# Two contraction tiles taken in turn in the four block products with sums of x

## The chip, the cores and the metric

The kernel runs on one core of one Trainium2 chip. The metric is device time in microseconds. Three runs of the kernel before gave 2202.29, 2205.82 and 2205.59 us; their median is 2205.59 us.

## The reference

One inference step of a two-layer decoder trunk, for a prompt of 512 tokens and 8 sample tokens that share the weights, all in float32:

```python
for layer in range(2):
    x = x + 0.5 * swiglu(rms_norm(x, norm_ffn1[layer]), ffn1_w_in[layer], ffn1_w_out[layer])
    # layer 0: retention heads and state-space heads; layer 1: latent attention
    x = x + mixer(rms_norm(x, norm_mix[layer]))
    x = x + 0.5 * swiglu(rms_norm(x, norm_ffn2[layer]), ffn2_w_in[layer], ffn2_w_out[layer])
y = rms_norm(x, final_norm_w)

def swiglu(h, w_in, w_out):
    gate, up = jnp.split(h @ w_in, 2, axis=-1)
    return (jax.nn.silu(gate) * up) @ w_out
```

The model width is 1024, the inner width of each of the four feed-forward blocks 2816. The change touches the product `h @ w_in` of these blocks only. The outputs also hold the recurrent states and the new cache rows of the mixers, which the change does not touch.

## The kernel before

The 520 tokens lie along the free axis, in two halves of 260 columns (`TH`); the features lie on the 128 partitions, in 8 tiles of x. Every float32 operand is split into two fp32r parts, a high and a low one (`XH`, `XL` for x; `WH`, `WL` for weights), and a product of two float32 tiles is made of three matmuls: high weights by high x, high weights by low x, low weights by high x.

A feed-forward block makes its inner width in 22 groups of 128 gate and 128 up rows. Five groups per block use the plain helper `gemm` (L396): for each contraction tile and each of the two output rows it issues six matmuls, the three part products on both column halves. The halves run first, second for high by high, then second, first for high by low, then first, second for low by high. The output products of the blocks use `gemm` too.

The other 17 groups (`S_GROUPS`) use `strassen` (L430), a scheme with seven block products instead of eight. With four blocks that makes 68 such steps in the program. One step is 7 products of 12 matmuls, each with 128x128 weights and a 260-column operand, on three PSUM banks. In issue order they are:

- product 1 (bank `xb`): a weight chunk of the ring by tiles of x,
- product 5 (`yb`): weight sums by sums of x, `tsum(0)`,
- product 6 (`xb`): weight sums by sums of x, `tsum(1)`,
- product 2 (`zb`): a weight chunk by tiles of x,
- product 7 (`xb`): a weight chunk by sums of x, `tsum(2)`,
- product 3 (`yb`): weight sums by tiles of x,
- product 4 (`xb`): a weight chunk by sums of x, `tsum(3)`.

(The numbers of products 7, 2 and 4 are only names here.) Each product contracts over four tiles `kp` and issues the three part products of one tile before it goes to the next tile (`product`, L455). The two users of plain x, `block(0, 0)` and `block(1, 0)`, read the first column half of four tiles; `block(1, 1)` reads the second half of four tiles. The sums of x (`TMH`, `TML`) are stored two contraction tiles to a row, side by side: an even `kp` lies in columns 0 to 259 of a row, an odd `kp` in columns 260 to 519 of the same row. A row is 576 floats long, 2304 bytes, which is a multiple of 64; 260 floats are 1040 bytes, which is 16 more than a multiple of 64.

The order of the work is written out by hand for every engine, with semaphores. PE waits before a product for the split weights (`w_split`, or `s_low` for weight sums), before product 6 and product 7 for copies of a bank that ScalarE makes (`copied`), and before product 4 for an addition of VectorE (`evicted`, raised at L877). The semaphore increments of a product hang on its last matmul. Weight chunks come through a ring of four slots that SP's queue loads, ScalarE rounds (L387) and VectorE completes (L393).

Of the kernel before, what the change touches and what calls it, by code (L numbers as in the profile page):

```python
# [18 lines left out]
P = 128  # L19
# [5 lines left out]
TH = T // 2  # L25
# [108 lines left out]
def make_plan(phases):  # L134
    plan = Plan()
    for ph in phases:
        if ph in FFNS:
            ffn_steps(plan, ph)
        elif ph == "hyb":
            hyb_steps(plan)  # L140
        else:
            mla_steps(plan)
    plan.step("final stats")
    while len(plan.chunks) % R:
        plan.chunks.append(("pad", False, False))
    for _ in range(R):
        plan.chunks.append(("pad", False, False))
    return plan
# [91 lines left out]
def program(nc, io, phases=PHASES):  # L240

    plan = make_plan(phases)
# [53 lines left out]
    PS = nc.alloc_psum_tensor("psum", [P, 8, 512], F32)  # L296
# [6 lines left out]
    w_used = sem("w_used")  # L303
    acc_full = [sem(f"acc_full{i}") for i in range(2)]
# [17 lines left out]
    product_done, copied = sem("product_5_6_3_done"), sem("product_1_5_6_copied")  # L322
    evicted = sem("up_half_gate_added_scaled")

    def bank0(step):
        return 4 * plan.set_of[step]
# [19 lines left out]
    def acquire(pe, step, i=None):  # L346

        n = plan.turn_of[step]
        if n:
            pe.wait_ge(acc_free[plan.set_of[step]], n if i is None else n + i)  # L350
# [71 lines left out]
    def s_index(step):  # L422

        return len(S_GROUPS) * ffn_index[step[0]] + S_GROUPS.index(step[2])
# [5 lines left out]
    def strassen(pe, step):  # L430


        acquire(pe, step)
        n, b0, j = plan.first[step], bank0(step), s_index(step)
        zb, yb, xb = b0, b0 + 1, b0 + 2

        def ring(c):
            pe.wait_ge(w_split, n + c + 1)
            return WH[:, (n + c) % R, :], WL[:, (n + c) % R, :]

        def sums(s):
            pe.wait_ge(s_low, 3 * j + s + 1)
            return SMH[:, s, :], SML[:, s, :]

        def block(r, half):
            cols = slice(half * TH, (half + 1) * TH)
            return lambda kp: (XH[:, 2 * kp + r, cols], XL[:, 2 * kp + r, cols])

        def tsum(t):
            if step[2] == S_GROUPS[0]:  # L450
                pe.wait_ge(x_summed, 12 * ffn_index[step[0]] + 8 + t + 1)
            cols = lambda kp: slice(kp % 2 * TH, (kp % 2 + 1) * TH)
            return lambda kp: (TMH[:, t, kp // 2, cols(kp)], TML[:, t, kp // 2, cols(kp)])

        def product(bank, w, rhs, fresh):  # L455
            for kp in range(4):
                wh, wl = (v[:, kp * P:(kp + 1) * P] for v in w)
                xh, xl = rhs(kp)
                nc.tensor.matmul(PS[:, bank, 0:TH], wh, xh, start=fresh and kp == 0, stop=False, skip_group_check=True)  # L459
                nc.tensor.matmul(PS[:, bank, 0:TH], wh, xl, start=False, stop=False, skip_group_check=True)  # L460
                mm = nc.tensor.matmul(PS[:, bank, 0:TH], wl, xh, start=False, stop=kp == 3, skip_group_check=True)  # L461
            return mm

        product(xb, ring(0), block(0, 0), True).then_inc(w_used, 1)
        product(yb, sums(0), tsum(0), True).then_inc(product_done, 1)
        pe.wait_ge(copied, 3 * j + 1)
        product(xb, sums(1), tsum(1), False).then_inc(product_done, 1)
        product(zb, ring(1), block(1, 0), True).then_inc(w_used, 1)
        pe.wait_ge(copied, 3 * j + 3)
        product(xb, ring(2), tsum(2), False).then_inc(w_used, 1)  # L470
        product(yb, sums(2), block(1, 1), False).then_inc(product_done, 1)
        pe.wait_ge(evicted, 3 * j + 1)
        product(xb, ring(3), tsum(3), False).then_inc(acc_full[plan.set_of[step]], 1)

    def x_rhs(k):
        return XH[:, k, :], XL[:, k, :]
# [99 lines left out]
    def _(pe):  # L576
# [8 lines left out]
        def pe_steps(steps):  # L585
            for step in steps:
                f = step[0]
                if kind(step) == "P":
                    gemm(pe, step, 2, KD, x_rhs)
                elif kind(step) == "S":  # L590
                    strassen(pe, step)
                else:
                    lo, hi = SECTIONS[section_of(step)]
                    t0, n0 = hidden_tile(lo), KF * ffn_index[f] + lo
                    gemm(pe, step, 2, hi - lo, lambda k: (HH[:, t0 + k, :], HL[:, t0 + k, :]),
                         before_k=(lambda k: pe.wait_ge(hl_done, n0 + k + 1)) if step[2] == 0 else None)
# [2670 lines left out]
```

## Time and profile before

| | |
|---|---|
| median of three runs | 2205.59 us |
| profiled execution | 2208.71 us, span 2207.0 us |
| PE (matmul) | 2157.6 us busy, 18666 matmuls |
| PEld (weight load) | 2076.0 us busy, 18666 loads |
| VectorE | 1583.4 us |
| ScalarE | 1035.6 us |
| GpSimd | 171.3 us |
| mean granted clock of TensorE | 0.994 |

The span is the time from the first to the last instruction of the profiled execution. A matmul's recorded duration overlaps the next matmul's, so the cost of one matmul in a dense stretch is the distance from its start to the next start; the timeline gives starts to 0.01 us. PEld runs beside PE. The line of a matmul is that of its issue in the code: L415 for `gemm`, and L459, L460, L461 for high by high, high by low and low by high in `product`.

### The profile page before, as it was taken

To read this page: it belongs to the slowest core of one execution; us is meant where nothing else is said; L and a number is where in the kernel's file an instruction comes from. 1 tells how busy PE (TensorE), PEld (TensorE's weight loads), DVE (VectorE), ACT (ScalarE), POOL (GpSimd) and SP (SyncE) were. 2 spreads that over 40 slices of the span, in tenths; PEclk is the share of its full clock that TensorE was granted. 3 is DMA by queue.
4 is the path that set the end of the run, shared out by engine and by line. 5 is a ranking of instruction groups with operands and counts; after the bars stand their busy time and mean duration, and the time that the engine had idled before them with its cause. 6 is when DMAs were issued, how large, how long until landed. Compare 5 with 4: busy or idle time off the path is not lost.

```text
span 2207.0 us, 47374 instructions
## 1 busy us (share of the span) xinstructions
PE 2157.6 (98%) x18666; PEld 2076.0 (94%) x18666; DVE 1583.4 (72%) x2534; ACT 1035.6 (47%) x1861; POOL 171.3 (8%) x243
## 2 busy tenths in 40 slices
PE   9999999999999999999999999999999989999997
PEld 8999999998888999999999999999986679999997
DVE  6888776787436557878768788876557747788875
ACT  6444444552324435444436444444346535445443
POOL 0000002022100010000001000002114511000001
PEclk9999999999999999999999999999999999999999
DMA  4333333233333323333332333333447823333333
GB/s 142 96 110 97 106 101 98 85 103 97 122 125 106 96 87 96 97 107 95 106 101 87 96 92 115 96 98 103 154 149 237 277 83 96 101 92 115 92 101 106
DMA packets 117639, 246.28 MB, mean 112 GB/s; under 512 B 15104, under 2 KB 15376, under 8 KB 116096
## 3 DMA queue, kind: packets, MB, share of 16 engines
q1 hardware_dynamic: 103248, 188.86, 28.4%
q0 software_dynamic: 14048, 54.49, 7.2%
q8 instruction: 148, 2.42, 0.4%
q14 instruction: 51, 0.42, 0.1%
q10 hardware_dynamic: 144, 0.09, 0.0%
HBM read 233.11 MB, written 9.95 MB: 110 GB/s over the span
## 4 chain that ended last, share of the span: by engine, by line
PE 86%; DVE 8%; ACT 3%; issue 1%; DMA 1%; SPq 0%; DVEq 0%; ACTq 0%
PE psum L415 49%; PE psum L460 10%; PE psum L459 10%; PE psum L461 10%; DVE w_low L393 2%; PE psum L2711 1%; PE psum L2726 1%; PE psum L1518 1%; DMA w_raw<-in_weights_dram 1%; DVE conv_sum L1948 1%; PE psum L2798 1%; ACT w_high L387 1%; DVE probs_by_key L3138 1%; PE psum L2696 1%; PE psum L2756 0%
## 5 line engine op out<-in xcount | busy, mean ns | idle before, releaser
L393 DVE TENSOR_TENSOR w_low<-w_raw,w_high 128x512 fp32r<-128x512 f32 x703 | 498.0, 719 | 295.2 <-ACT w_high L387 292.8
L387 ACT ACTIVATE w_high<-w_raw 128x512 fp32r<-128x512 f32 x703 | 433.2, 624 | 321.6 <-PE psum L415 222.2
L415 PE MATMUL psum<-x_high,w_high 128*128 128x260 f32 x1664 | 338.9, 285 | 10.0 <-DVE x_low L840 4.2
L415 PE MATMUL psum<-x_high,w_low 128*128 128x260 f32 x1664 | 334.8, 283 | 0.0
L415 PE MATMUL psum<-x_low,w_high 128*128 128x260 f32 x1664 | 329.1, 279 | 0.0
L415 PE MATMUL psum<-hidden_high,w_low 128*128 128x260 f32 x1408 | 283.4, 283 | 0.0
L415 PE MATMUL psum<-hidden_high,w_high 128*128 128x260 f32 x1408 | 283.2, 282 | 0.0
L415 PE MATMUL psum<-hidden_low,w_high 128*128 128x260 f32 x1408 | 278.0, 278 | 0.0
L415 PEld LDWEIGHTS psum<-x_high,w_high 128*128 128x128 f32 x1664 | 256.1, 188 | 17.2 <-DVE x_low L840 6.2
L415 PEld LDWEIGHTS psum<-x_low,w_high 128*128 128x128 f32 x1664 | 259.3, 188 | 0.0
L415 PEld LDWEIGHTS psum<-x_high,w_low 128*128 128x128 f32 x1664 | 253.4, 188 | 0.0
L415 PEld LDWEIGHTS psum<-hidden_low,w_high 128*128 128x128 f32 x1408 | 219.6, 188 | 0.0
L415 PEld LDWEIGHTS psum<-hidden_high,w_high 128*128 128x128 f32 x1408 | 216.6, 188 | 0.0
L415 PEld LDWEIGHTS psum<-hidden_high,w_low 128*128 128x128 f32 x1408 | 214.3, 188 | 0.0
L701 ACT ACTIVATE w_sums_high<-w_sums 128x512 fp32r<-128x512 f32 x204 | 129.0, 632 | 169.8 <-DVE w_sums L958 125.8
L459 PE MATMUL psum<-x_sums_high,w_high 128*128 128x260 f32 x544 | 153.2, 282 | 2.0 <-DVE gate_up L877 1.9
L461 PE MATMUL psum<-x_sums_high,w_sums_low 128*128 128x260 f32 x544 | 153.7, 282 | 0.0
L461 PE MATMUL psum<-x_sums_high,w_low 128*128 128x260 f32 x544 | 153.6, 282 | 0.0
L460 PE MATMUL psum<-x_sums_low,w_sums_high 128*128 128x260 f32 x544 | 153.3, 282 | 0.0
L460 PE MATMUL psum<-x_sums_low,w_high 128*128 128x260 f32 x544 | 153.3, 282 | 0.0
L460 PE MATMUL psum<-x_low,w_high 128*128 128x260 f32 x544 | 153.1, 281 | 0.0
L461 PE MATMUL psum<-x_high,w_low 128*128 128x260 f32 x544 | 152.8, 281 | 0.0
(440 smaller groups left out, 4360.2 us busy)
## 6 DMA issues: line engine op xcount, KB each, us to landing
w_raw<-in_weights_dram SPq DMA_DIRECT2D x704, 256.0 KB, 2.7
cache_pages<-in_cache_pages_dram POOLq DMA_DIRECT2D x128, 272.0 KB, 4.3
ret_sample_state<-in_state_ret_dram POOLq DMA_DIRECT2D x2, 2048.0 KB, 8.2
out_ret_s_dram<-ret_sample_state POOLq DMA_DIRECT2D x2, 2048.0 KB, 6.6
out_y_dram<-residual SPq DMA_DIRECT2D x8, 260.0 KB, 2.2
ssm_sample_state<-in_state_ssm_dram POOLq DMA_DIRECT2D x2, 1024.0 KB, 5.4
out_ssm_s_dram<-ssm_sample_state POOLq DMA_DIRECT2D x2, 1024.0 KB, 4.8
residual<-in_x_dram SPq DMA_DIRECT2D x3, 520.0 KB, 8.0
```

The source lines that it names most:

```text
L387: nc.scalar.activation(WH[:, slot, :], WRAW[:, slot, :], ACT.Copy).then_inc(w_high, 1)
L393: nc.vector.tensor_tensor(WL[:, slot, :], WRAW[:, slot, :], WH[:, slot, :].bitcast(F32), ALU.subtract).then_inc(w_split, 1)
L415: mm = nc.tensor.matmul(PS[:, b0 + 2 * m + half, 0:cols], w, x[:, half * cols:(half + 1) * cols], start=start, stop=stop)
L459: nc.tensor.matmul(PS[:, bank, 0:TH], wh, xh, start=fresh and kp == 0, stop=False, skip_group_check=True)
L460: nc.tensor.matmul(PS[:, bank, 0:TH], wh, xl, start=False, stop=False, skip_group_check=True)
L461: mm = nc.tensor.matmul(PS[:, bank, 0:TH], wl, xh, start=False, stop=kp == 3, skip_group_check=True)
L701: nc.scalar.activation(SMH[:, s, :], SR[:, (0, 1, 1)[s], :], ACT.Copy).then_inc(s_high, 1)
L1518: nc.tensor.matmul(PS[:, b + m, jt * P:NP_], VTOK[:, jt, m * P:(m + 1) * P], ST[:, soff[jt]:soff[jt] + n], start=jt == 0, stop=jt == NTT - 1)
L1948: ins = nc.vector.scalar_tensor_tensor(CACC[:, m, 0:NP_], cr[:, k:k + NP_], w[k], CACC[:, m, 0:NP_], ALU.mult, ALU.add)
L2696: mm = nc.tensor.matmul(PS[:, b + tt, :], k, w, start=st, stop=sp_)
L2711: nc.tensor.matmul(PS[:, b + bank, col:col + n], Q[:, h, it * P:n], KTT[:, h, 0:n], start=True, stop=False)
L2726: mm = nc.tensor.matmul(out[64 * g:64 * g + 64, col:col + n * P], V[:, jt, (2 * m + g) * VD:(2 * m + g + 1) * VD], PT[g][:, at_:at_ + n * ...
```

## The change

A new function `paired_product` takes the contraction tiles in pairs, 0 with 1 and 2 with 3. For a pair it issues high by high on the one and then on the other tile, then high by low on the one and the other, then low by high on the one and the other. The four products whose x operand is a sum of x use it; the other three still use `product`. The matmuls, their operands, banks, waits and semaphore increments are the same; only the order of the 12 matmuls in these four products differs.

```diff
+        def paired_product(bank, w, rhs, fresh):
+            for p in range(2):
+                blocks = [(v[:, kp * P:(kp + 1) * P], x) for v, i in ((w[0], 0), (w[0], 1), (w[1], 0))
+                          for kp, x in ((kp, rhs(kp)[i]) for kp in (2 * p, 2 * p + 1))]
+                for n, (wt, x) in enumerate(blocks):
+                    mm = nc.tensor.matmul(PS[:, bank, 0:TH], wt, x, start=fresh and p == 0 and n == 0,
+                                          stop=p == 1 and n == 5, skip_group_check=True)
+            return mm
+
...
-        product(yb, sums(0), tsum(0), True).then_inc(product_done, 1)
+        paired_product(yb, sums(0), tsum(0), True).then_inc(product_done, 1)
         pe.wait_ge(copied, 3 * j + 1)
-        product(xb, sums(1), tsum(1), False).then_inc(product_done, 1)
+        paired_product(xb, sums(1), tsum(1), False).then_inc(product_done, 1)
         product(zb, ring(1), block(1, 0), True).then_inc(w_used, 1)
         pe.wait_ge(copied, 3 * j + 3)
-        product(xb, ring(2), tsum(2), False).then_inc(w_used, 1)
+        paired_product(xb, ring(2), tsum(2), False).then_inc(w_used, 1)
         product(yb, sums(2), block(1, 1), False).then_inc(product_done, 1)
         pe.wait_ge(evicted, 3 * j + 1)
-        product(xb, ring(3), tsum(3), False).then_inc(acc_full[plan.set_of[step]], 1)
+        paired_product(xb, ring(3), tsum(3), False).then_inc(acc_full[plan.set_of[step]], 1)
```

## Rows read from the trace of the kernel before

**Rows 1.** The page, parts 1 and 4: busy times, and the chain by engine.

```profile
PE 2157.6 (98%) x18666; PEld 2076.0 (94%) x18666; DVE 1583.4 (72%) x2534; ACT 1035.6 (47%) x1861; POOL 171.3 (8%) x243
...
PE 86%; DVE 8%; ACT 3%; issue 1%; DMA 1%; SPq 0%; DVEq 0%; ACTq 0%
```

**Rows 2.** Line L459: count of one form, and what its idle time ended on.

```profile
L459 PE MATMUL psum<-x_sums_high,w_sums_high x544: 277/280/283, 59.4 to 2155.7; 128*128 128x260 f32 x182
...
  DVE gate_up L877: 4.8, 7
```

**Rows 3.** Busy times in a stretch with one strassen step (us, PE, PEld, DVE, ACT, POOL, clock).

```profile
57.90:68.00 10.10, 10.10 (x88) 10.10 (x87) 8.25 (x14) 4.97 (x10) 0.00 (x0) 1.00 0.48 131
```

**Rows 4.** Timeline of PE, last strassen step (start us, duration us): products by their tiles.

```profile
2151.74 0.28 PE L459 MATMUL psum<-x_high,w_high 128*128 128x260 f32 x1
...
2153.16 0.28 PE L459 MATMUL psum<-x_sums_high,w_sums_high 128*128 128x260 f32 x1
...
2153.52 0.28 PE L459 MATMUL psum<-x_sums_high,w_sums_high 128*128 128x260 f32 x1
...
2153.88 0.28 PE L459 MATMUL psum<-x_sums_high,w_sums_high 128*128 128x260 f32 x1
...
2154.24 0.28 PE L459 MATMUL psum<-x_sums_high,w_sums_high 128*128 128x260 f32 x1
...
2154.60 0.28 PE L459 MATMUL psum<-x_sums_high,w_sums_high 128*128 128x260 f32 x1
...
2154.95 0.28 PE L459 MATMUL psum<-x_sums_high,w_sums_high 128*128 128x260 f32 x1
...
2155.31 0.28 PE L459 MATMUL psum<-x_sums_high,w_sums_high 128*128 128x260 f32 x1
...
2155.66 0.28 PE L459 MATMUL psum<-x_sums_high,w_sums_high 128*128 128x260 f32 x1
...
2156.02 0.28 PE L459 MATMUL psum<-x_high,w_high 128*128 128x260 f32 x1
...
2157.44 0.28 PE L459 MATMUL psum<-x_sums_high,w_high 128*128 128x260 f32 x1
...
2158.88 0.28 PE L459 MATMUL psum<-x_high,w_sums_high 128*128 128x260 f32 x1
...
2160.30 0.28 PE L459 MATMUL psum<-x_sums_high,w_high 128*128 128x260 f32 x1
...
2161.72 0.40 PE L415 MATMUL psum<-hidden_high,w_high 128*128 128x260 f32 x2
```

**Rows 5.** The same view, first strassen step: one tile of product 5, and two product starts.

```profile
59.41 0.28 PE L459 MATMUL psum<-x_sums_high,w_sums_high 128*128 128x260 f32 x1
59.53 0.28 PE L460 MATMUL psum<-x_sums_low,w_sums_high 128*128 128x260 f32 x1
59.65 0.28 PE L461 MATMUL psum<-x_sums_high,w_sums_low 128*128 128x260 f32 x1
59.77 0.28 PE L459 MATMUL psum<-x_sums_high,w_sums_high 128*128 128x260 f32 x1
...
60.85 0.28 PE L459 MATMUL psum<-x_sums_high,w_sums_high 128*128 128x260 f32 x1
...
62.27 0.28 PE L459 MATMUL psum<-x_high,w_high 128*128 128x260 f32 x1
```

**Rows 6.** The chain in order of time, after the first strassen step: start us, us, matmuls.

```profile
68.14 11.41 PE psum L415 x96
```

**Rows 7.** Line L460: the weight loads of the second matmul on a tile.

```profile
L460 PEld LDWEIGHTS psum<-x_sums_low,w_sums_high x544: 187/188/189, 59.4 to 2155.7; 128*128 128x128 f32 x182
```

**Rows 8.** Line L461: the weight loads of the third.

```profile
L461 PEld LDWEIGHTS psum<-x_sums_high,w_sums_low x544: 187/188/188, 59.5 to 2155.8; 128*128 128x128 f32 x182
```

## The prediction

> **What bounds the kernel now.** I read the page's busy times and chain first, then the waits of the changed lines, then the starts of matmuls in the timeline. PE is busy 98% of the span and the chain that ends last runs through PE for 86% of it [rows 1], so a change in PE's pace moves the end nearly one to one where PE does not wait. In a stretch that holds one strassen step it does not: 10.10 us of 10.10, at a granted clock of 1.00 (2.4 GHz), while VectorE has 8.25 and ScalarE 4.97 us of work [rows 3]. In the whole program the first line of the products found its engine idle for 4.8 us in 7 places, all on the addition that product 4 waits for [rows 2]. Of the step's engines PE is the bound.
>
> What a matmul costs there is the distance between starts, not its duration: 0.28 us each, but 0.12 us apart [rows 5]. A `gemm` stretch shows the pace better: 96 matmuls of the same shape in 11.41 us, 118.9 ns each [rows 6].
>
> **What the changed part costs now.** 544 matmuls of one form, in two products of four tiles, make 68 steps [rows 2]. The four products with sums of x run, in the last step, from 2153.16 to 2154.60, to 2156.02, from 2157.44 to 2158.88 and from 2160.30 to 2161.72: 1.44, 1.42, 1.44 and 1.42 us, together 5.72 us [rows 4]. The first step has 1.44 and 1.42 us for the first two as well, 2094 us earlier [rows 5]. So the pace repeats, and 68 x 5.72 = 389 us of the profiled 2208.71 us lie in 3264 matmuls whose order changes.
>
> **What the change removes and adds.** No matmul, load, wait or increment is added or removed. The waits before a product cover its whole weight chunk, and the increments hang on its last matmul, which is the same one. Nothing is moved past another engine's or queue's work: SP's and POOL's queues see the same events. What may differ is the distance between starts, and it can differ in two ways.
>
> First, weights. Before, the first two matmuls on a tile use the same high weights one after the other; after, no two neighbours share weights. The trace has as many loads as matmuls, 18666 each [rows 1]; the load before the second matmul takes 188 ns [rows 7], as does the one before the third [rows 8], which brings other weights. The starts go 59.41, 59.53, 59.65, 59.77, each 0.12 us on, whether the weights repeat or not [rows 5]. So I take 0 for the lost repetition; 0.01 us of rounding bounds it at 10 ns for each of 16 tiles a step, 68 x 16 x 10 ns = +10.9 us, and from the other side at the same with a minus. The Trainium skill ("TensorE: Matmul & The Clock Gate", Part 2, "Step-by-step: what each phase is for") says that weights typically stay put over many matmuls and are loaded once for all of them. By that rule the old order would have had a load to save per tile and the new one would not; at the page's 128/1.2, an estimated 107 ns, 1088 more exposed loads would be +116 us. The equal counts above speak against it here.
>
> Second, the x operand. The old order stays three matmuls on one tile: first half, first, first, second, second, second (of a stored row). The new order goes first, second, first, second throughout, two addresses 1040 bytes apart. That the pace depends on this the rows do show, by a little:
> - Product 1 reads first halves only: 2151.74 to 2153.16, 1.42 us. Product 3 reads second halves only: 2158.88 to 2160.30, 1.42 us [rows 4]. Neither half is slow.
> - In product 6, which changes half at each tile, tiles in the first half take 0.35 us (2154.60 to 2154.95, 2155.31 to 2155.66), tiles in the second 0.36 us [rows 4]. In product 5 all four take 0.36 us (2153.16, 2153.52, 2153.88, 2154.24, 2154.60).
> - `gemm` runs first, second, second, first, first, second and so changes half four times in six matmuls, against two in six in the old products and six in six in the new. Its pace is 118.9 ns, 1.426 us for 12 matmuls [rows 6].
>
> No row shows halves in strict turn, so this is the one unknown. The value is that of the nearest row, `gemm`: its halves change most often, its tiles too lie side by side in a row. 4 x 1.426 = 5.705 us a step in place of 5.72: -0.015 us, over 68 steps -1.0 us. Below, every tile could run at product 6's fast tiles: 0.35 x 4 = 1.40 us a product, 5.60 us a step, -0.12 x 68 = -8.2 us. Above, a price per change of half: product 5, with four changes (three within, one on leaving), takes 0.02 us more than the products that never change, 5 ns a change; twelve changes make 1.48 us a product, 5.92 us a step, +0.20 x 68 = +13.6 us. Product 6 has as many changes and takes 1.42 us, so the mean price is 2.5 ns: 1.45 us, 5.80 us a step, +5.4 us.
>
> **The sum.** 2208.71 - 1.0 = 2207.7 us on the profiled execution, which stands 3.1 us above the median of the runs. On the median: 2205.6 - 1.0 = 2204.6 us. Nothing becomes late next: 0.015 us a step cannot bring out VectorE, which has 1.85 us of slack in the stretch of rows 3, and product 4's wait follows from the end of product 7 through VectorE's addition with the unchanged product 3 between.
>
> **The rivals.**
> 1. Every change of half costs. The place is the distance of starts in the four products; the price 2.5 ns a change (+5.4 us, 2211 us), up to 5 ns (+13.6 us, 2219 us). It decides as slower from 2.2 ns on (5.68 + 48 x 0.0022 = 5.785 us a step, +4.4 us over all). For it: product 5 and product 7 are the slowest of the seven. Against: product 6 and 4 change as often at 1.42 us, and `gemm` changes more often at no more.
> 2. Strict turn puts the pace at product 6's fast tiles: -8.2 us, 2197.4 us. For it: these tiles are among the shortest, and they come right after a change of half. Against: a slow tile follows each time, and no product in the rows is under 1.42 us.
> 3. All products settle at product 5's steady 0.36 us a tile: 1.44 x 4 = 5.76, +0.04 x 68 = +2.7 us, 2208.3 us.
> 4. All settle at the 1.42 us of the products that keep to one half: 5.68, -2.7 us, 2202.9 us.
> 5. The repeated weights did save something that the rounding hides: up to +10.9 us, 2216 us. The equal loads speak against it.
> 6. The order on the chip is not the one written, PE taking matmuls otherwise than issued: no change, 2205.6 us. The timeline has them in order of issue, so I give it nothing.
>
> **How the numbers follow.** The forecast has 0.50, rival 1 0.10, rival 2 0.15, rival 3 0.14, rival 4 0.10, rival 5 0.01. A measurement of this kernel can tell about 0.2%, 4.4 us. The forecast and rivals 3 and 4 lie inside that, 0.74; rival 2 outside on the fast side, rivals 1 and 5 on the slow side. The three runs before spread over 3.5 us, which moves about 0.05 of the inner cases out: faster 0.18, same 0.69, slower 0.13. The likeliest case and its neighbours hold 2202 to 2209 us; to leave out no more than 0.2 the range takes in most of rival 2's way down and the mean price of rival 1: 2198 to 2211 us.
>
> **What would show it.** After, the timeline of a strassen step has pairs of one line's matmuls in the four products, and their starts tell the case: 1.42 to 1.43 us from product to product for the forecast, 1.40 for rival 2, 1.44 for rival 3, 1.45 or more for rival 1. Products 1, 2 and 3 should keep their 1.42 us, the count of loads its 18666, and the idle time on the addition of VectorE its few us. A time under 2201 or over 2210 us, or a gain that lies outside these products, makes the forecast wrong.

## The result: 2.5 us slower, and where the profile after shows them

22 runs of each kernel, side by side, gave 2206.15 us before (2200.88 to 2209.56) and 2208.64 us after (2205.79 to 2213.73). The ratio is 1.0014, with a 95% interval of 1.0008 to 1.0021: slower by 1.8 to 4.6 us. The profiled execution after took 2206.76 us, with a span of 2205.1 us; it is one run, and lies under the profiled one of before, against the sign of the medians. The two traces say why: the mean distance between starts in the strassen steps, waits left out, went from 118.9 to 119.5 ns, 3.6 us over 5712 matmuls, while the waits and the time of all other matmuls happen to add up to 5.7 us less. So paces within the traces are compared here, not the two spans.

Single runs tell little. The time of a run goes with its granted clock averaged over the whole run: in the runs of the kernel before that were taken beside the experiments, 22 runs at 0.993 took 2207.5 us in the mean and 12 runs at 0.997 took 2201.2 us.

The page after, part 1 and part 4, to set beside [rows 1]:

```profile
PE 2159.1 (98%) x18666; PEld 2078.6 (94%) x18666; DVE 1585.1 (72%) x2534; ACT 1034.9 (47%) x1861; POOL 171.3 (8%) x243
...
PE 88%; DVE 7%; ACT 3%; issue 1%; DMA 0%; SPq 0%; DVEq 0%; ACTq 0%
```

The counts are the same, as forecast; so is the bound. The stretch of [rows 3] again (us, PE, PEld, DVE, ACT, POOL, clock, DMA share, GB/s):

```profile
57.90:68.00 10.10, 10.10 (x87) 10.10 (x86) 7.93 (x15) 4.81 (x10) 0.00 (x0) 1.00 0.48 149
```

PE is busy all through at a granted clock of 1.00 (2.4 GHz), the level of before. The stretch is not the same work: the first step began at 57.99 us before and at 56.89 us here, so it ends inside the stretch and some `gemm` follows, and the 87 matmuls for 88 say nothing by themselves. Line L460, `paired_product`, to set beside [rows 2, 7, 8]: the loads of the matmuls that were the second and third on a tile, the matmuls of the first, and the idle time of the line:

```profile
L460 PE MATMUL psum<-x_sums_high,w_sums_high x544: 280/282/285, 58.3 to 2153.1; 128*128 128x260 f32 x182
L460 PEld LDWEIGHTS psum<-x_sums_low,w_sums_high x544: 187/188/188, 58.4 to 2153.2; 128*128 128x128 f32 x182
...
L460 PEld LDWEIGHTS psum<-x_sums_high,w_sums_low x544: 187/188/188, 58.7 to 2153.5; 128*128 128x128 f32 x182
...
  DVE gate_up L886: 1.2, 3
```

A load takes 188 ns as before. The wait for VectorE's addition was 1.2 us in 3 places here, for 4.8 us in 7 before [rows 2]; these are single runs.

The chain of waits after (start us, us, matmuls of a line in a row), last strassen step, and the gemm stretch behind the first one, to set beside [rows 6]:

```profile
67.09 11.41 PE psum L415 x96
...
2151.00 2.88 PE psum L460 x24
...
2155.30 1.44 PE psum L460 x12
...
2158.18 1.44 PE psum L460 x12
```

The x24 are products 5 and 6: 2.88 us for 24 matmuls, 120.0 ns each; products 7 and 4 have 1.44 us for 12, again 120.0 ns. `gemm` keeps its 118.9 ns. The timeline of the same step (start us, duration us), to set beside [rows 4]:

```profile
2150.84 0.40 PE L460 MATMUL psum<-x_sums_high,w_sums_high 128*128 128x260 f32 x2
...
2153.72 0.28 PE L468 MATMUL psum<-x_high,w_high 128*128 128x260 f32 x1
...
2155.14 0.40 PE L460 MATMUL psum<-x_sums_high,w_high 128*128 128x260 f32 x2
...
2156.58 0.28 PE L468 MATMUL psum<-x_high,w_sums_high 128*128 128x260 f32 x1
...
2158.02 0.40 PE L460 MATMUL psum<-x_sums_high,w_high 128*128 128x260 f32 x2
...
2159.46 0.40 PE L415 MATMUL psum<-hidden_high,w_high 128*128 128x260 f32 x2
```

Products 5 and 6 together take 2.88 us, product 2 then 1.42, product 7 1.44, product 3 1.44 and product 4 1.44. Product 3 is not changed, reads second halves only, and had 1.42 us [rows 4].

From the starts in the trace, which are whole nanoseconds, come the paces: medians over the 68 steps, in us for 12 matmuls, in order of issue. "Step" is the sum of the seven. Medians leave out waits, and they hide it where a product has two paces (e9, e14, f1 and f2; the text gives the counts).

| kernel | 1 | 5 | 6 | 2 | 7 | 3 | 4 | step |
|---|---|---|---|---|---|---|---|---|
| before | 1.422 | 1.435 | 1.427 | 1.418 | 1.435 | 1.420 | 1.427 | 9.984 |
| after | 1.421 | 1.439 | 1.440 | 1.421 | 1.439 | 1.440 | 1.440 | 10.040 |
| e1_no_repeat | 1.421 | 1.435 | 1.427 | 1.418 | 1.435 | 1.420 | 1.427 | 9.983 |
| e2_same_half_pairs | 1.422 | 1.429 | 1.420 | 1.424 | 1.429 | 1.420 | 1.420 | 9.964 |
| e4_both_on_64 | 1.422 | 1.442 | 1.440 | 1.430 | 1.435 | 1.422 | 1.432 | 10.023 |
| e6_starts_a | 1.422 | 1.442 | 1.458 | 1.434 | 1.433 | 1.422 | 1.441 | 10.052 |
| e9_same_256 | 1.422 | 1.427 | 1.423 | 1.425 | 1.402 | 1.420 | 1.434 | 9.953 |
| e3_low_reversed | 1.422 | 1.429 | 1.438 | 1.422 | 1.433 | 1.420 | 1.433 | 9.996 |
| e5_only_7 | 1.422 | 1.435 | 1.427 | 1.418 | 1.438 | 1.440 | 1.430 | 10.010 |
| e14_one_more | 1.422 | 1.409 | 1.440 | 1.425 | 1.408 | 1.420 | 1.432 | 9.956 |
| f1_run14 | 1.425 | 1.405 | 1.403 | 1.425 | 1.408 | 1.420 | 1.440 | 9.926 |
| f2_run15 | 1.424 | 1.437 | 1.440 | 1.422 | 1.433 | 1.420 | 1.440 | 10.016 |
| f3_sums_fast | 1.422 | 1.405 | 1.403 | 1.425 | 1.408 | 1.420 | 1.428 | 9.911 |
| f4_out_fast | 1.424 | 1.405 | 1.403 | 1.425 | 1.408 | 1.420 | 1.428 | 9.913 |

The rows that are not listed agree to 1 ns with one that is: e7 and e11 with before, e10 and e13 with after, e12 with e3.

A step has become longer by 56 ns: 34 in the four products whose order changed, 20 in product 3, 2 in the others. 68 x 0.056 = 3.8 us, which the measured interval of 1.8 to 4.6 us holds.

### The profile page after: what moved, and what is told of

It reads as the page before. It is cut to its first block, busy times and chain, and to the rows that moved or that the text cites. A ratio compares the mean times of both kernels' runs of the same rounds, so it can differ in the third digit from the quotient of the medians.

```text
span 2205.1 us, 47374 instructions
## 1 busy us (share of the span) xinstructions
PE 2159.1 (98%) x18666; PEld 2078.6 (94%) x18666; DVE 1585.1 (72%) x2534; ACT 1034.9 (47%) x1861; POOL 171.3 (8%) x243
## 4 chain that ended last, share of the span: by engine, by line
PE 88%; DVE 7%; ACT 3%; issue 1%; DMA 0%; SPq 0%; DVEq 0%; ACTq 0%
PE psum L415 49%; PE psum L460 18%; PE psum L468 4%; PE psum L469 4%; PE psum L470 4%; DVE w_low L393 1%; PE psum L2720 1%; PE psum L2735 1%; PE psum L1527 1%; DVE conv_sum L1957 1%; PE psum L2807 1%; DVE probs_by_key L3147 1%; PE psum L2705 1%; PE psum L1514 0%; ACT w_high L387 0%
## 5 line engine op out<-in xcount | busy, mean ns | idle before, releaser
L415 PE MATMUL psum<-x_high,w_high 128*128 128x260 f32 x1664 | 338.9, 285 | 8.9 <-DVE x_low L849 3.1
L468 PE MATMUL psum<-x_high,w_high 128*128 128x260 f32 x544 | 152.7, 281 | 0.0
L945 DVE TENSOR_TENSOR w_sums_low<-w_sums,w_sums_high 128x512 fp32r<-128x512 f32 x204 | 136.0, 688 | 11.4 <-ACT w_sums_high L710 6.3
L676 ACT ACTIVATE silu_gate<-gate_up 128x520 f32<-128x520 f32 x88 | 56.2, 638 | 171.1 <-DVE gate_up L898 160.5
L1132 POOL TENSOR_TENSOR square_sums<-squares 128x520 f32<-128x520 f32 x6 | 7.9, 1322 | 1448.5 <-ACT squares L648 1448.5
L460 PE MATMUL psum<-x_sums_high,w_high 128*128 128x260 f32 x544 | 109.5, 283 | 0.4 <-DVE gate_up L886 0.4
```

Source lines behind the costliest of these rows:

```text
L415: mm = nc.tensor.matmul(PS[:, b0 + 2 * m + half, 0:cols], w, x[:, half * cols:(half + 1) * cols], start=start, stop=stop)
L460: mm = nc.tensor.matmul(PS[:, bank, 0:TH], wt, x, start=fresh and p == 0 and n == 0, stop=p == 1 and n == 5, skip_group_check=True)
L676: nc.scalar.activation(SGT[:, g % 2, :], GU[:, g % 2, 0, :], ACT.Silu).then_inc(silu_done, 1)
L945: nc.vector.tensor_tensor(SML[:, s, :], SR[:, (0, 1, 1)[s], :], SMH[:, s, :].bitcast(F32), ALU.subtract).then_inc(s_low, 1)
```

## The experiments

F is a matmul on the first stored half, S one on the second. "Entry" is the place where a turn F S F S begins. The diffs are cut to the lines that carry the change; helper functions and the lines that store the sums at their new places are left out.

**What is it that strict turn costs?** Theory A: the starts of the x operands. Theory B: the weights, which no longer repeat. e1_no_repeat keeps the old order of halves and takes the weights apart:

```diff
-                blocks = [... for v, i in ((w[0], 0), (w[0], 1), (w[1], 0)) for kp ... (2 * p, 2 * p + 1)]
+                blocks = [... for kp in (2 * p, 2 * p + 1) for v, i in ((w[0], 0), (w[1], 0), (w[0], 1))]
```

> Two theories of why the four changed products go from 1.435 and 1.427 us (12 matmuls) to 1.439 and 1.440 us, and the unchanged product 3 from 1.420 to 1.440 us. Theory A: the pace follows the sequence of start addresses of the x operand; strict turn of two starts 16 bytes apart modulo 64 holds every matmul at a mean of 120.0 ns, and the state carries on into product 3. Theory B: what counts is that neighbours no longer share weights. This kernel stays on one tile for three matmuls, as before, but orders them high by high, low weights by high x, high weights by low x, so no neighbours share weights. A: products 5, 6, 7, 4 as before, 1.435, 1.427, 1.435, 1.427 us, and product 3 1.420. B: 1.44 us in all four, and product 3 1.44.

The chain of e1_no_repeat, products 5 and 6 and then 7 of the first step:

```profile
58.16 2.86 PE psum L460 x24
62.44 1.43 PE psum L460 x12
```

Every product has the pace of before to 1 ns, so B falls. The one run, 2200.27 us at a mean granted clock of 0.997, is no gain: at that clock the kernel before took 2199.58 to 2203.16 us. e2_same_half_pairs keeps the turn of tiles and of weights, but pairs tiles of the same half, 0 with 2 and 1 with 3 (2304 bytes, 9 x 256, apart):

```diff
-                          for kp, x in ((kp, rhs(kp)[i]) for kp in (2 * p, 2 * p + 1))]
+                          for kp, x in ((kp, rhs(kp)[i]) for kp in (p, p + 2))]
```

> Two tiles in turn as in the change, but the pairs are tiles 0 with 2 and 1 with 3, so six matmuls read first halves and then six read second halves. Weights never repeat and two tiles alternate, but the start address changes its place modulo 64 only once within a product. A: 1.42 to 1.43 us in the four products, product 3 at 1.420; 5.70 us a step or less, so 1 to 3 us under the kernel before in all. B (turn taking and weights): 1.44 us in the four products and 1.44 in product 3, 2 to 4 us over the kernel before.

```profile
58.51 2.85 PE psum L460 x24
62.78 1.43 PE psum L460 x12
65.63 1.42 PE psum L460 x12
```

The same view, products 5 and 6, 7, 4. The products keep 1.42 to 1.43 us and product 3 its 1.420: taking tiles in turn is free, and what costs is taking the halves in turn. The time, 2206.31 us in 12 runs, is no different from the kernel before: ratio 1.0003 (0.9994 to 1.0012).

**Which property of the starts?** e4_both_on_64 moves the second half of all sums by 28 columns, so that both starts are multiples of 64 bytes (1152 bytes apart):

```diff
-            cols = lambda kp: slice(kp % 2 * TH, (kp % 2 + 1) * TH)
+            cols = lambda kp: slice(STARTS[t][kp % 2], STARTS[t][kp % 2] + TH)   # STARTS: (0, 288) for all four
```

> The change's order, but the second half of a stored row of sums starts at column 288 instead of 260, so that both halves start at multiples of 64 bytes; the two operands still alternate at a distance of 1152 bytes. The sums are rounded by two instructions instead of one for this (32 more in the program, off PE). A: the four products take what product 1 takes, 1.42 us, product 3 is back at 1.420; 2 to 3 us under the kernel before. B: 1.44 us in all, as in the changed kernel. A third theory, that alternating between two distant addresses costs by itself, also says 1.44.

Time 2207.89 us, ratio 1.0014 (1.0006 to 1.0023); the chain of its first step:

```profile
58.54 2.88 PE psum L461 x24
62.85 1.43 PE psum L461 x12
65.70 1.43 PE psum L461 x12
```

Products 5 and 6 stay at 120 ns, so starting on a multiple of 64 does not remove the cost. Products 7 and 4 came down a little, to 1.435 and 1.432 us, and product 3 is back at 1.422. e6_starts_a puts both halves 16 bytes past a multiple of 64 for product 5, 32 for product 6 and 48 for product 7, 1152 bytes apart as well.

```diff
+    STARTS = ((4, 292), (8, 296), (12, 300), (0, 296))
```

> The change's order with four placements of the two halves modulo 64 bytes, one for each of the four sums: product 5 both at 16, product 6 both at 32, product 7 both at 48, product 4 first at 0 and second at 32. A: product 5 runs at product 3's usual pace, 1.42 us; products 6 and 7 near it (1.40 to 1.43, never seen); product 4, the only one with two different starts, at 1.43 to 1.44. B: all four at 1.44 us.

Product 6 got slower still, 1.458 us for e4's 1.440, products 5 and 7 stayed within 2 ns of e4; one run took 2210.2 us. The next thought was A2, that starts equal modulo 256 bytes are free. e9_same_256 stores the tiles of products 5 and 6 1280 bytes apart, with product 7's as in the change:

```diff
+    TILES = [[0, 320, 640, 960], [1280, 1600, 1920, 2240], [2560, 2820, 3136, 3396], [3712, 3972, 4232, 4492]]
```

> The change's order with the tiles of the first two sums (products 5 and 6) stored 1280 bytes apart, five times 256, so all their starts are equal modulo 256; the third sum (product 7) as in the change, 1040 bytes from tile to tile of a pair; the fourth (product 4) packed at 1040 bytes throughout. The run with both halves on multiples of 64 kept 120.0 ns in strict turn at 1152 bytes apart, which is 128 modulo 256. Theory A2: what counts is the start modulo 256, and turns between equal starts are free: products 5 and 6 at 1.42 to 1.43 us, product 7 at 1.439. Theory C: alternating between two tiles that lie side by side costs whatever their starts: 1.44 us in all four.

The chain of e9_same_256: the first step's products 5 and 6, and 7, and product 7 of the fourth step.

```profile
58.80 2.85 PE psum L460 x24
63.07 1.40 PE psum L460 x12
...
112.92 1.44 PE psum L460 x12
```

Products 5 and 6 lost the cost, as A2 says (one run, 2200.43 us). But product 7, which is in strict turn with starts 1040 bytes apart as in the change, took 1.40 us (116.8 ns a matmul) in 52 of 68 steps and 1.44 us in 16: two paces of the same instructions. Other address bits could have done it (A3: the low parts lie 768 bytes further there), or what ran before the turn (D). e3_low_reversed takes the order F S S F F S in the four products; e10, e11 and e12 shift the low parts of the sums by 256, 512, 768 and 1024 bytes, under the order of the change, of the kernel before, and of e3.

```diff
# e3: the two tiles of the low part in the other order
-                          for kp, x in ((kp, rhs(kp)[i]) for kp in (2 * p, 2 * p + 1))]
+                          for kp, x in ((kp, rhs(kp)[i]) for kp in ((2 * p + 1, 2 * p) if i else (2 * p, 2 * p + 1)))]
# e10, e11, e12: one tile for each sum, shifted
+    TML = [at(f"x_sums_low{t}", [P, 2, ROW], TM_OFF + (4 + t) * 2 * ROW * 4 + SHIFT[t], F32R)[:, :, 0:T] for t in range(4)]
```

> The change's order, with the second tile first for the high by low matmuls: first half, second, second, first, first, second, as in gemm, whose pace is 118.9 ns. Theory A2 (sequence of starts): 1.427 us in products 5, 6, 7 and 4, and product 3 at about 1.42. Theory C (alternation of neighbouring tiles costs per change): with four changes of six instead of six, between 1.43 and 1.44 us.

> In the run with tiles 1280 bytes apart, product 7 kept the change's order and its two starts, yet ran at 1.402 us instead of 1.439; what differed there is the distance from the high part to the low part of its sums, 19200 bytes instead of 18432, 768 more. This kernel has the change's order in all four products and moves only the low parts: by 256 bytes for product 5, 512 for product 6, 768 for product 7, 1024 for product 4. Theory A3 (the pace follows the starts of the whole sequence, low parts included, by address bits above 256 too): product 7 at about 1.40 again, one or two of the others also under 1.42, the one whose shift leaves the deciding bits alone at 1.44. Theory D (product 7's pace there came from the products before it, not from the distance): 1.44 us in all four.

> The order of the kernel before (three matmuls on a tile) with the same four shifts of the low parts, 256, 512, 768 and 1024 bytes for products 5, 6, 7 and 4. Theory A3: the paces move here too, within 1.40 to 1.44 us, and not in the same places as in strict turn. Theory D: 1.435, 1.427, 1.435, 1.427 us as before.

> The order first, second, second, first, first, second (as in gemm) in the four products, with the same shifts of the low parts. Without shifts these ran at 1.429, 1.438, 1.433 and 1.433 us. Theory A3: at least one of them goes under 1.42 us. Theory D: as without shifts, within 0.005 us.

e10 has the paces of after, e11 those of before, e12 those of e3, to 1 ns in every product. A3 falls. One run each: 2206.6, 2206.79 and 2202.97 us. e3's own run took 2207.46 us, and its products 6, 7 and 4 missed the 1.427 us of A2 by 11, 6 and 6 ns. That left D: what ran before.

**Does a turn carry its pace on?** e5_only_7 has only product 7 in turn:

```diff
-        product(xb, ring(2), tsum(2), False).then_inc(w_used, 1)
+        paired_product(xb, ring(2), tsum(2), False).then_inc(w_used, 1)
```

> Only product 7 takes its tiles in turn; products 5, 6 and 4 are as before. If the held pace carries on from the end of product 7 into product 3, product 3 runs at 1.440 us here too and products 5, 6 and 4 at 1.435, 1.427 and 1.427 as before; if product 3 was slow in the changed kernel for another reason, it is at 1.420 here.

The timeline of its first step: the starts of product 7, of the unchanged product 3, and of product 4.

```profile
62.63 0.40 PE L460 MATMUL psum<-x_sums_high,w_high 128*128 128x260 f32 x2
...
64.07 0.28 PE L468 MATMUL psum<-x_high,w_sums_high 128*128 128x260 f32 x1
...
65.51 0.28 PE L468 MATMUL psum<-x_sums_high,w_high 128*128 128x260 f32 x1
```

1.44 us for product 3 as well: with the turn ahead of it every one of its gaps is 120 ns in the first step, where in the kernel before they vary from 114 to 121. (Product 2, first halves behind the slow turn of product 6 in the change, did not inherit the pace: 1.421 us.) One run took 2209.29 us. e7_gemm_turn puts `gemm` in strict turn and leaves the strassen steps as before:

```diff
-                    for half in (1, 0) if x is xl else (0, 1):
+                    for half in (0, 1):
```

> The kernel before, with gemm's high by low matmuls also in the order first half, second half, so that all six matmuls of a block take the halves in strict turn; the seven-product steps are as before. gemm has 10080 matmuls at a mean of 118.9 ns. If strict turn of these two starts holds 120.0 ns anywhere, this costs 1.1 ns each, 11 to 12 us in all (0.5%). If it is special to the sums of x, nothing changes.

Its chain, a stretch behind a strassen step and one of the same shape in a mixer:

```profile
66.86 11.52 PE psum L415 x96
...
530.98 11.23 PE psum L415 x96
```

11.52 us is 120.0 ns a matmul, 11.23 is 117.0 ns, from the same line of code; most stretches keep to one of the two from end to end. All stretches behind strassen steps got the slow one. Over all, 119.33 ns for 118.93: 10080 x 0.40 = 4.0 us, and the time is 2209.08 us, ratio 1.0019 (1.0006 to 1.0031).

**Can the entry be chosen?** A run of first halves shows a pattern of five gaps, repeated: about 117, 118, 121, 119, 118 ns. In e9's trace the turns at 1.40 us were entered from another place in this pattern than those at 1.44. In the change the turn of products 5 and 7 comes after 13 first halves: 12 of the product ahead and one of its own. Two kernels change this; both have gemm in turn too.

```diff
# e13: second half first in the four products and in gemm
-                          for kp, x in ((kp, rhs(kp)[i]) for kp in (2 * p, 2 * p + 1))]
+                          for kp, x in ((kp, rhs(kp)[i]) for kp in (2 * p + 1, 2 * p))]
# e14: products 5 and 7 as F F S F S F S F S F S S, product 4 as S S F S F S F S F S F F
+            blocks = a[:1] + [m for pair in zip(a[1:], b) for m in pair] + b[-1:]
```

> The change's four products and gemm in strict turn throughout, each begun with the second half: the turn in products 5 and 7 is entered after 12 matmuls of the first half in place of 13, in product 4 after 13 of the second in place of 12, and gemm goes on with product 4's turn. Theory D (strict turn has two paces, 120.0 and 116.8 ns, and what ran before picks one at entry): another entry can pick the other one; where it does, a product shows 1.40 us, and gemm after a strassen step 116.8 ns, 11.2 us for 96 matmuls; with all of them fast the time falls by 8 + 20 us, to about 2180 us, with none it is 2212 us. Theory E (the pace belongs to the addresses of these operands, 1040 bytes apart, and no entry changes it): 1.44 us in products 5, 6, 7, 4 and 3, 11.52 us for the 96 matmuls, 2212 us.

> As the kernel before, but here the turn in products 5 and 7 is entered after 14 matmuls of the first half (first, first, second, first, second, ... second, second), in product 4 after 14 of the second, and gemm is in strict turn, first half first. Theory D: the gaps of a run of first halves repeat with period five, and in the run with operands 1280 bytes apart the fast turn was entered from the gap that comes 14th here: products 5 and 7 at 1.40 us, product 6 and 4 and gemm unknown; 2200 us or less if products 5, 6 and 7 are fast. Theory E: 1.44 us in product 6, 1.43 to 1.44 in 5 and 7 (each has two pairs of equal halves), 2211 us.

The chain of e13_other_entry: products 5 and 6, 7, 4, and gemm behind them.

```profile
57.69 2.88 PE psum L460 x24
62.00 1.44 PE psum L460 x12
64.86 1.44 PE psum L460 x12
66.30 11.52 PE psum L415 x96
```

e13 told nothing apart: I had miscounted. With the second half first, product 6 ends on a first half, and so does what runs ahead of product 5; the run is 1 + 12 = 13 again, and everything stayed at 120.0 ns (2210.07 us, ratio 1.0029, 1.0016 to 1.0041, gemm in turn included). The same miscount is in e14's text for product 4, which came after 2 + 12 + 2 = 16 second halves. The chain of e14_one_more:

```profile
59.02 2.85 PE psum L465 x24
63.29 1.41 PE psum L465 x12
66.12 1.43 PE psum L465 x12
```

Products 5 and 7 took 1.41 us in 52 and 55 of 68 steps, with the same matmuls as in the change and one moved. Theory E, that the addresses alone set it, falls. In these 52 steps, where product 5 ends S S, product 6 was slow again (1.440); in 13 of the other 16, with product 5 slow, it was fast. Time 2207.54 us, ratio 1.0009 (0.9998 to 1.0021), with gemm in turn at 119.11 ns.

**Does the turn keep it, and where does it pay?** f1_run14 holds product 5's last S back behind product 6's first F, so that the turn goes through both; 7 begins F F and ends S S; product 4 and gemm are in turn. f2_run15 has products 5 and 6 as in the change, but product 4 S first, and gemm S first, so that a step is reached with an F behind it.

```diff
# f1
+        issue(p5, '00101010101')
         pe.wait_ge(copied, 3 * j + 1)
+        p6 = halves(xb, sums(1), tsum(1), False, product_done)
+        issue(p6, '0')
+        issue(p5, '1')
+        issue(p6, '01010101011')
...
+        issue(halves(xb, ring(2), tsum(2), False, w_used), '001010101011')
...
+        issue(halves(xb, ring(3), tsum(3), False, acc_full[plan.set_of[step]]), '010101010101')
# f2: products 5 and 6 '010101010101', 7 as in f1, 4 '101010101010'; gemm: for half in (1, 0)
```

> The four sums products and gemm in strict turn, each turn of a strassen step entered after 14 matmuls of one half: product 5 begins with two first halves, its last second half is issued after the first matmul of product 6, so that the turn runs on through product 6; product 7 begins with two first halves and ends with two second halves, so that product 4 is entered after 14 second halves; gemm goes on with product 4's turn. Theory D (the entry picks one of two paces, 120.0 or 116.8 ns, and the turn keeps it): products 5, 6 and 7 at 1.40 to 1.41 us in most steps, step about 9.90 us; if 14 second halves are an entry to the fast pace too, product 4 at 1.40 to 1.41 us and gemm after it 11.2 us for 96 matmuls, together about 2180 us, if not about 2203 us. Theory E (the pace belongs to the addresses): 1.44 us in product 6 and 4, 2211 us.

> As the kernel before, but product 4 begins with a second half, after 15 second halves in a run, and gemm begins with the second half and so goes on with the turn; product 5 is entered after a run of first halves of 14 too, because the turn ahead of the step ends on one; product 6 goes on with its turn. Theory D: products 5, 6 and 7 at 1.40 to 1.41 us in most steps; if 15 second halves are an entry to the fast pace, product 4 at 1.40 us and gemm at 11.2 us for 96 matmuls, about 2180 us, if not about 2203 us. Theory E: 1.44 us in products 6 and 4, 2211 us.

The chain of f1_run14, second step and the gemm behind it:

```profile
79.94 2.81 PE psum L464 x24
84.17 1.41 PE psum L464 x12
87.00 1.44 PE psum L464 x12
88.44 8.64 PE psum L415 x72
```

Products 5 and 6 took 2.81 us for 24, in 64 of 68 steps, product 7 1.41 in all; the turn of product 4 came out slow and handed its 120.0 ns on to gemm (8.64 us for 72). So the gain went to gemm, whose mean distance is 119.28 ns for 118.93, +3.5 us against -3.9 us in the steps: 2205.74 us, ratio 1.0001 (0.9989 to 1.0013). The chain of f2_run15, products 5 and 6 of two steps:

```profile
79.38 2.80 PE psum L464 x24
...
97.98 2.88 PE psum L464 x24
```

2.80 us in 32 steps and 2.88 in 36, at the same count of 14. The count is therefore not the state. The traces show what goes with it, the place in the five-gap pattern. Take the last two gaps ahead of the first S, the later one ending where S starts. In all 32 steps at 2.80 us they were 121 and 119 ns, or 120 and 120; in those at 2.88 they were 117 or 118 and then 120 or 121 (32 steps), or 117 and 118 in either order (4). The same holds for every entry of products 5 and 7 (in e5 and e9 of product 7 alone) into strict turn in the change, e5, e9, e10, e13, e14 and f1 to f4: 627 entries gave 1.40 to 1.41 us, all behind 121 and 119 or 120 and 120, and 597 gave 1.43 to 1.44, none of them behind these. One count can meet the pattern at different places, because product 1 did not begin at the same place in all steps. Time 2205.6 us, ratio 1.0005 (0.9993 to 1.0018); gemm's mean distance of 119.48 ns would alone cost 5.5 us, more than this interval allows (up to 4.0), and the difference is not explained. Product 4 had 1.440 us here as well: entries after 13, 14, 15 and 16 second halves have all left it at 1.43 to 1.44 us.

f3_sums_fast takes f1's products 5, 6 and 7, product 4 by half (six F, six S) and gemm in its old order. f4_out_fast adds gemm of the output steps in turn, entered after 9 first halves, which is 14 less one period:

```diff
# f3
+        issue(halves(xb, ring(3), tsum(3), False, acc_full[plan.set_of[step]]), '000000111111')
# f4: gemm_lead, for the output steps, with lead = 9
+        order = [0] * lead + [1, 0] * (total - lead) + [1] * lead
```

> Products 5, 6 and 7 in strict turn with their entries after 14 first halves (as in the run before that had them at 1.405, 1.403 and 1.408 us), product 4 by half (six first, six second), gemm in its old order. Theory D: step about 9.91 us against 9.984 before, 68 x -0.07 = -4.8 us, 2201.5 us; about 0.2% faster than before, the first version that is. Theory E, that these were chance or that something else in the step gives the time back: product paces as before or waits that grow by as much, 2206 us.

> As the kernel before, and the 4224 gemm matmuls of the output steps in strict turn too, the second half 8 matmuls behind the first, so that each step is entered after 9 first halves in a row (five less than 14, the period of the gaps in such a run). Theory D: the output steps at 116.8 ns a matmul against 118.9, 4224 x -2.1 ns = -9 us more, 2192 us; should the entry be the slow one, 120.0 ns and +4.5 us, 2206 us. Theory E: 120.0 ns, 2211 us. A cost of its own: a weight chunk is given back 8 matmuls, 1 us, later, and the next one wanted 1 us earlier; waits at the chunk borders would show that.

The chain of f3_sums_fast, second step and the output step behind it, and then the same of f4_out_fast:

```profile
79.44 2.81 PE psum L464 x24
83.68 1.41 PE psum L464 x12
86.50 1.43 PE psum L464 x12
87.93 8.56 PE psum L415 x72
```

```profile
79.85 2.81 PE psum L496 x24
84.08 1.41 PE psum L496 x12
86.91 1.43 PE psum L496 x12
88.34 8.43 PE psum L446 x72
```

In both, products 5, 6 and 7 are fast in all 68 steps. f3 took 2202.75 us in 12 runs, ratio 0.9981 (0.9970 to 0.9991): 4.2 us faster than before by the ratio, of 5.0 that the step's 73 ns give. In f4 the output steps have 8.43 us for 72 matmuls in place of 8.56, 117.1 ns; it took 2199.03 us in 8 runs, ratio 0.9962 (0.9949 to 0.9975), 8.4 us faster than before by the ratio. By the mean distance in gemm (118.23 ns for f3's 118.96) f4 should lie 7 us under f3; the medians lie 3.7 apart, and the two intervals don't tell whether something is missing. The waits at the chunk borders that its text feared are not there: in the two profiled runs the gaps over 200 ns behind matmuls of gemm add up to 28.3 us in f4 and 27.4 us in f3, while its dense gaps add up to 7.3 us less. Against the kernel before, the paces of f4 give 11.9 us, and the measured 8.4 us (5.5 to 11.3) leaves a part of that unexplained.

## Why the prediction was wrong

It gave most weight to no measurable change, with a step shorter by 0.015 us. The time lay inside its range, but the kernel became slower, and by the pace of its rival 3.

- **The step that failed** is "The value is that of the nearest row, `gemm`: its halves change most often". Strict turn does not run at gemm's 118.9 ns; the change measured 120.0. The four products take 5.758 us, not 5.705, against 5.724 before, all from whole nanoseconds: 68 x 34 ns = +2.3 us where -1.0 was forecast. Gemm itself, put in strict turn, left 118.93 as well (e7): its row was that of another sequence, F S S F F S, and sequences are not ordered by how often they change half. In product 7 the old order, e2, e3 and the change are four of them with four paces: 1.435, 1.429, 1.433 and 1.439 us.
- **Rival 3** had the right pace, 1.44 us for all four, and +2.7 us; I gave it 0.14. Its row was there: product 5 held 0.36 us a tile [rows 4], 120 ns a matmul within the rounding (119.6 from whole nanoseconds). It named no cause for that pace, and it left out product 3, so its agreement with the time is partly luck.
- **"Products 1, 2 and 3 should keep their 1.42 us"** failed for product 3. Of the 3.8 us of the step's paces, 68 x 20 ns = 1.4 us are its own. The argument treated a matmul's price as its own, while here the turn ahead of it sets its gaps (e5).
- **Rival 1**, a price for each change of half, falls: strict turn changes half at every matmul and runs at 116.8 ns when it is entered well, less than the 118.3 of product 3 or 118.5 of product 1, which never change.
- **Rival 2**, strict turn at the pace of product 6's fast tiles, was wrong for the change (1.44) but right about what is possible: 1.403 to 1.408 us in f3, where it had said 1.40. With products 5, 6 and 7 there f3 gained 4.2 us (2.0 to 6.6) of the 8.2 that rival 2 priced for four.
- **Right**: the cost of weights is 0. In e1 no two neighbours share weights, and every pace is that of before. The Trainium skill ("TensorE: Matmul & The Clock Gate", Part 2, "Step-by-step: what each phase is for") says that weights typically stay put over many matmuls, so that they can be loaded once. No load was saved here: after, as before, the trace has 18666 loads for 18666 matmuls. The +116 us that the prediction set against this took 107 ns for a load, where the trace has 188 ns [rows 7]; e1 shows that neither is exposed. Also right: the counts, the bound, the granted clock, and that VectorE does not come out. Its addition made PE wait no longer after (1.2 us for 4.8, one run each).

What is shown: the pace depends on the sequence of operand starts modulo 256 bytes (e2, e4, e6, e9; e10 to e12 for the higher bits) and on the state at entry, which a turn then keeps (e5, e7, e14, f1, f3, f4). For entries after first halves the place in the five-gap pattern tells fast from slow without exception. What in the chip holds that state is not shown, nor what sets the place at which product 1 begins, nor whether any entry from second halves is fast: the counts of 13 to 16 were tried, not the places.

## What to carry to other kernels

When an engine is dense, price a new order by its own sequence: the row of a similar order was only 1 ns off in 120 here, and that gave the sum the wrong sign. Read starts in a stretch long enough to divide (24 or 96 matmuls), not one gap, and look at the unchanged work behind the changed one, for it can inherit the pace. If one code line shows two steady paces in one trace, find what ran before it: moving one matmul at the entry took products 5 and 7 from 1.44 to 1.41 us in 52 and 55 of 68 steps.

## What the runs showed of the hardware that was not expected

- Dense 260-column matmuls with operands alternating between starts 1040 bytes apart have two steady paces, 120.0 and 116.8 ns, at the same granted clock (1.00), with the same instructions (e7: 11.52 and 11.23 us for 96; f2: 2.88 and 2.80 us for 24).
- The pace can outlive the turn: the 12 second halves of product 3 behind a slow turn took 120.0 ns each (after, e5); behind one that ended S S, or behind the old order, 118.3. The first halves of product 2 behind product 6's slow turn took 118.4 (after).
- Which of the two paces a turn takes after a run of first halves goes with the last two gaps ahead of its first second half: 121 and 119 or 120 and 120 ns ahead of all 627 turns at the shorter pace, and of none of the 597 at the longer.
- Moving operands by multiples of 256 bytes changed no product by more than 1 ns (e10 to e12), while moving both halves of product 6's sums by 32 bytes made it slower by 18 ns (e6 beside e4, 1.458 for 1.440 us; what ran ahead of it had moved by 16 bytes).
